# Turning a dilated head's shares one quarter product later

### What does this kernel compute?

```python
def dilated_mixer(h, w_in, w_out, cos, sin):
    # 3 rates (1, 4, 16), 8 heads of 128
    q, k, v, z = jnp.split(h @ w_in, [G * E, 2 * G * E, 2 * G * E + E], axis=-1)
    q = apply_rope(q.reshape(B, S, G, H, Dh), cos, sin)
    k = apply_rope(k.reshape(B, S, G, H, Dh), cos, sin)
    v = v.reshape(B, S, H, Dh)
    for g in range(G):
        r = DIL_RATES[g]
        half = DIL_WINDOWS[g] // (2 * r)
        o, lse = banded_attention(to_strided(q[:, :, g], r)[:, :, :, None],
                                  to_strided(k[:, :, g], r), to_strided(v, r), half)
        outs.append(from_strided(o[:, :, :, 0], r, B))
        lses.append(from_strided(lse[..., 0], r, B))
    wts = jax.nn.softmax(jnp.stack(lses, axis=0), axis=0)
    o = jnp.sum(wts[..., None] * jnp.stack(outs, axis=0), axis=0)
    y = o.reshape(B, S, E).astype(h.dtype) * jax.nn.silu(z)
    return y @ w_out
```

### Which lines change?

The turn of the calendar in which a head's shares are turned goes from 39 to 40, and the ten bundles' scalings, turns of probabilities and value products, and the gate, go one turn later with it. What comes before the turn of the shares (scores, the way through HBM) keeps its turns.

```diff
             for j in range(BUNDLES):
                 at(b + (10, 12, 14, 16, 18, 20, 22, 24, 26, 28)[j], scores, hd, j)
-                at(b + 40 + j, self.add, "scale", hd, j)
-                at(b + 41 + j, p_turn, hd, j)
-                at(b + 43 + j, values, hd, j)
+                at(b + 41 + j, self.add, "scale", hd, j)
+                at(b + 42 + j, p_turn, hd, j)
+                at(b + 44 + j, values, hd, j)
...
             at(b + 36, self.add, "share_park", hd)
             at(b + 37, self.add, "share_gather", hd)
-            at(b + 39, lambda: self.add("share_turn", hd, self.take(st_banks, "share", hd)))
-            at(b + 54, lambda: self.add("gate", hd, o_room[hd]))
+            at(b + 40, lambda: self.add("share_turn", hd, self.take(st_banks, "share", hd)))
+            at(b + 55, lambda: self.add("gate", hd, o_room[hd]))
```

### Where does the old version spend its time?

The page is one execution under the profiler, slowest core; times in us unless marked ns, Lnnn a source line. Parts: engine busy times, 40 slices in busy tenths (PEclk is TensorE's granted clock), DMA queues, the critical chain, the costliest instruction groups (busy, mean ns, idle before and its releaser), DMA issues.

```text
span 3045.3 us, 33756 instructions
## 1 busy us (share of the span) xinstructions
PE 2820.8 (93%) x13053; PEld 2272.3 (75%) x13053; DVE 1415.0 (46%) x2742; ACT 1111.5 (36%) x2075; POOL 991.9 (33%) x669
## 2 busy tenths in 40 slices
PE   5999999699999999999989997778899999999998
PEld 4788887578888788887777645446777888888886
DVE  5543445345445445454445268889433212212224
ACT  5111114243443444434434458854523212112122
POOL 2222323443434334344312352231323323223231
PEclk8999999899999999999999999789999999999998
DMA  5332332322222222122121210000111111111211
GB/s 203 102 92 69 91 90 63 114 71 63 64 58 70 58 57 68 51 72 61 46 84 29 80 54 21 1 1 1 64 55 35 43 54 47 47 53 38 60 40 65
DMA packets 302778, 185.22 MB, mean 61 GB/s; under 512 B 11743, under 2 KB 296987, under 8 KB 301339
## 3 DMA queue, kind: packets, MB, share of 16 engines
q1 hardware_dynamic: 301466, 178.88, 20.1%
q10 hardware_dynamic: 1152, 4.19, 0.4%
HBM read 169.77 MB, written 13.28 MB: 60 GB/s over the span
## 4 chain that ended last, share of the span: by engine, by line
PE 80%; DVE 9%; issue 3%; ACT 3%; POOL 3%; DMA 1%; SPq 1%; DVEq 0%; ACTq 0%; POOLq 0%
PE psum L1290 68%; PE psum L1406 3%; PE psum L1355 2%; DVE top_t L1873 2%; DVE work_t L1875 2%; PE psum L1384 1%; PE psum L1528 1%; PE psum L1498 1%; PE psum L1423 1%; POOL w_lo_t L2357 1%; PE psum L1345 1%; POOL keep_t L2406 1%; PE psum L1508 1%; SPq L2456 1%; POOL work_t L2406 1%
## 5 line engine op out<-in xcount | busy, mean ns | idle before, releaser
L1290 PE MATMUL psum<-h_hi_t,w_hi_t 128*128 128x512 f32 x2576 | 1049.6, 407 | 62.1 <-POOL w_lo_t L2357 37.3
L1290 PE MATMUL psum<-h_hi_t,w_lo_t 128*128 128x512 f32 x2576 | 1017.0, 395 | 0.0
L1290 PE MATMUL psum<-h_lo_t,w_hi_t 128*128 128x512 f32 x2576 | 1017.0, 395 | 0.0
L2357 POOL TENSOR_TENSOR w_lo_t<-w_raw_t,w_hi_t 128x1024 fp32r<-128x1024 f32 (+4 forms) x223 | 487.2, 2185 | 1572.9 <-ACT w_hi_t L2032 1572.9
L1290 PEld LDWEIGHTS psum<-h_hi_t,w_hi_t 128*128 128x128 f32 x2576 | 492.4, 191 | 175.1 <-issue 51.7
L1290 PEld LDWEIGHTS psum<-h_hi_t,w_lo_t 128*128 128x128 f32 x2576 | 491.6, 191 | 107.3
L1290 PEld LDWEIGHTS psum<-h_lo_t,w_hi_t 128*128 128x128 f32 x2576 | 492.9, 191 | 97.8 <-issue 0.7
L2032 ACT ACTIVATE w_hi_t<-w_raw_t 128x1024 fp32r<-128x1024 f32 (+4 forms) x223 | 211.6, 949 | 390.3 <-PE psum L1290 198.0
L1672 DVE SCALAR_TENSOR_TENSOR x_t<-psum,mod_t,x_t 128x512 f32<-128x512 f32 x128 | 95.9, 750 | 301.0 <-PE psum L1290 300.9
L2148 ACT ACTIVATE prob_t<-prob_t,stat_t 128x256 f32<-128x256 f32 (+2 forms) x192 | 88.2, 460 | 239.2 <-DVE stat_t L1754 239.2
L1719 DVE TENSOR_TENSOR rot_t<-psum,cos_t 128x512 f32<-128x512 f32 x96 | 66.2, 689 | 210.8 <-PE psum L1290 193.2
(11 more groups left out here) (260 smaller groups left out, 3890.9 us busy)
## 6 DMA issues: line engine op xcount, KB each, us to landing
w_raw_t<-in_dil_w_in SPq DMA_DIRECT2D x64, 512.0 KB, 4.3
w_raw_t<-in_ada_w SPq DMA_DIRECT2D x48, 512.0 KB, 5.5
w_raw_t<-in_f_w_in SPq DMA_DIRECT2D x44, 512.0 KB, 3.8
w_raw_t<-in_conv_w_in SPq DMA_DIRECT2D x32, 512.0 KB, 4.3
w_raw_t<-in_w_mod SPq DMA_DIRECT2D x32, 512.0 KB, 5.6
w_first_t<-in_w_mod SPq DMA_DIRECT2D x8, 1024.0 KB, 13.5
x_park<-x_t SPq DMA_DIRECT2D x2, 4096.0 KB, 12.0
x_t<-x_park SPq DMA_DIRECT2D x16, 512.0 KB, 6.1
```

What stands on the lines that cost most here:

```text
L1290: done = e.matmul(bank_of(room), wp[:, s, k, :], ap[:, k, half_of(h)], start=(k == 0 and i == 0), stop=(k == kt - 1 and i == 2))
L2357: e.tensor_tensor(w_lo[:, s, 0:kt, :], w_raw[:, n % RAW, 0:kt, :], w_hi[:, s, 0:kt, :].bitcast(F32), ALU.subtract).then_inc(*up("w_lo", n))
```

### How fast was the old version?

| | |
|---|---|
| time, median of 3 runs | 3044.14 us (3040.36 to 3048.62) |
| time of the profiled execution | 3047.08 us |
| its span | 3045.3 us |
| TensorE matmul busy | 2820.8 us, 93% |
| VectorE busy | 1415.0 us, 46% |
| ScalarE busy | 1111.5 us, 36% |
| GpSimd busy | 991.9 us, 33% |
| share of TensorE in the chain that ended last | 80% |

### What was predicted before the run?

TensorE was taken to set the pace in the dilated heads. Six heads at about 3.2 us and one at 4.7 give 24 us, with 1 to 2 us for slow clock and 1 to 2 gained at the last: 3068 us, 3056 to 3080.

### Faster or slower?

| | before | after |
|---|---|---|
| time, median | 3042.25 us (3039.89 to 3048.62, 4 runs) | 3077.64 us (3073.32 to 3082.6, 4 runs) |
| time of the profiled execution | 3047.08 us | 3073.32 us |
| its span | 3045.3 us | 3071.5 us |
| TensorE matmul busy | 2820.8 us, 93% | 2821.6 us, 92% |
| share of TensorE in the chain that ended last | 80% | 76% |

A forecast was written before the change was run, and what follows sets the result against it.

The forecast's parts named there:

- The step from turn to queue: ScalarE's share copies fall behind the next weight block's split: TensorE loses about 3.1 us at the first head, 4.7 at the seventh.
- the arrival of the block: Next weight block's load, awaited by ScalarE's split: started by GpSimd's freeing of a buffer, not TensorE, so it won't come earlier.
- The 2.7 us of a quarter product: TensorE's work in front of the moved turn of the shares: 12 matmuls, about 2.7 us, from 33 begun in 7 us.
- The last head: Turn of the shares at the last head: no split behind it, so its wait goes, 1 to 2 us gained.
- the slow clock: TensorE's low clock behind each shares' wait: comes once per head either way; 1 to 2 us left for a longer spell.
- everything else keeps its distances: Scaling, turns of probabilities and values in the dilated heads keep their distances; no time change claimed.
- The way to the other side: ScalarE's copies meet no late split, all shares' waits go, 20 us: about 3020 us; chance 0.04 for faster by over 0.3%.

### Why was the prediction right?

**The main cause.** Moving a head's turn of the shares one quarter product later carried two short ScalarE copies across the start of the next product, behind the split of a weight block that has not landed. With only this order changed in the kernel before, it took 3083 us instead of 3042; with only this order put back in the changed kernel, it took 3046 us instead of 3078. The TensorE waits for these copies were 20.8 us in 8 before and 45.9 us in 7 after. The page "Perfetto Trace Analysis" of the Trainium skill, section "Tensor Engine Instruction (MATMUL, LD_WEIGHTS)", says that ScalarE's, VectorE's and GpSimd's queues are strictly first in, first out; the trace agrees: ScalarE idled 5.37 us, began the split at 680.83 us, and only then the copies, at 681.79 us.

**The step from turn to queue was right.** The prediction read from the plan that the split of the next block goes in at the start of a product, and from the trace that ScalarE idles 4.05 us for it at the first head and 6.34 us at the seventh. It added split and copies and took off the 2.7 us that TensorE has to do first. That made 24 us more waiting in seven heads, and 26.4 us were measured: six heads grew by 3.5 to 4.2 us where 3.2 were forecast, and the seventh by 4.0 us where 4.7 were. The prediction held the arrival of the block for untouched by the change, and it is so only nearly: at the first head SyncE issued the load 1.06 us after the end of ScalarE's swap, and 0.64 us after it before the change, because GpSimd's last step ahead of it took 0.83 us and had taken 0.45. The 2.7 us of a quarter product were right, but not by the reading given for them: 33 matmuls in 7 us would make 2.5 us for twelve, and that count takes in matmuls that began before the window. In the timeline they begin 0.227 us apart, which makes 2.7 us.

**The last head was right.** No split stands there, and its wait of 1.24 us is gone.

**The term that was too small is the slow clock.** The prediction said that it comes once a head either way, and left 1 to 2 us. At the first head, behind the old wait of 2.8 us, TensorE still did the turn of the shares in 0.81 us; behind 6.4 us it took 1.44 us, and the matmuls after it stayed at the low level until 687.91 (granted clock 0.50 from 682.5 to 687.5 us, which is 1.2 GHz of 2.4). The turn and the nine matmuls after it took 5.35 us, and 4.49 us before. Over the seven heads these stretches took 36.9 us, and 31.2 us before: 5.7 us more.

**How near the total came is partly luck.** The forecast was 24 us more than before. The profiled executions are 26 us apart. TensorE waits 25.5 us longer in all, but its busy time is only 0.8 us longer: most of what it lost to the clock in the seven heads it won elsewhere (at the last head the turn and nine matmuls took 2.96 us, and 4.24 us before). The medians are 35 us apart, because the profiled execution of before lies 4.8 us above its median and that of the change 4.3 us below its own. These 9 us are spread between executions of one kernel, and it goes along with the granted clock: of 19 executions of the kernel before, the fastest took 3037.47 us at a mean of 0.961, and the slowest 3054.03 us at 0.954. The forecast of 3068 us was 10 us low, within its range.

**That everything else keeps its distances was wrong at one place,** and the changed kernel hid it. The scaling of the second bundle also changed its neighbour: before, VectorE did it ahead of the sine product and the sum of a rotation (at 683.06 us, the sine product at 685.10), and one quarter later it stands behind them. The kernel before with only scalings, turns of probabilities, values and gate moved took 3039 us, no slower than before, because TensorE still lost 2.8 us at the shares first: at the first head the scaling ended at 688.26 us, and TensorE came for it 0.8 us later.

**The way to the other side was half wrong.** The prediction said that without a late split ahead of the copies the waits would go and leave about 3020 us. No run had the block land earlier, but in one the copies stood ahead of the split. There the shares' wait did go, but the kernel took 3046 us: TensorE now met VectorE's scaling of the second bundle too early, 21.4 us in 7 waits. In the kernel before, TensorE's waits for scaled bundles had been 1.1 us in 2. Only when the scalings of the second to the tenth bundle also went back to their old turns did the kernel take 3014 us, 27 us less than before the change.

**What stretches VectorE in that second chain** was not tried by itself. The late split held up the swap that the rotation needs by 0.9 us at the first head. The sine product, the sum and the scaling took 1.74, 2.62 and 2.11 us while GpSimd worked, and 0.68, 0.69 and 0.61 us beside an idle GpSimd. The page "SBUF — State Buffer" of the Trainium skill, section "Who interferes with whom", says that a VectorE instruction with two inputs in SBUF contends with a GpSimd instruction that reads SBUF; the times of the product and the sum agree with it. The scaling has one tile as its input, and that sentence does not speak of it.

### What carries over to other kernels?

Before moving a step by one place in a shared plan, list for every engine that has a part in it what stands between the old place and the new one, and whether that waits for something the plan does not control, such as a load. A short step behind a long wait costs the whole wait, even if its own inputs are ready: give each engine's part its own place. Here it gained 0.8% on the kernel before to move TensorE's part and leave ScalarE's copies and nine of VectorE's ten scalings where they were. And when a wait is the largest of its engine, look for the next one behind it before counting its time as won: here the shares' waits were lifted, and 21 us of waits came back three quarters later.

### What did the runs show of the hardware?

The low clock followed quite short pauses of TensorE. At the first head of the kernel before, after 2.79 us of waiting, the pitch of the 512-column matmuls went from 0.227 to 0.43 us within 1.2 us of restarting, and stayed there for eight matmuls. In all seven heads with such a wait the low level came, at the restart at the earliest and 1.7 us behind it at the latest. After 6.3 to 6.9 us of waiting it was there from the first instruction, in every head. So each 2.8 us wait cost more than its length: with the waits for shares and scaled bundles gone, seven heads took 30.9 us less, 1.7 times the 18.5 us of idle time that went. The profiled execution of before took 4.8 us more than the median of its kernel; beside the kernel with only the bundles moved, whose waits for the shares are nearly the same (20.5 us in 8), it is 26.9 us less for 17.1 us of idle time, 1.6 times.
